# Ones products ahead of the first keys, another split of the gate units, and more places for weight units

### What is the reference?

```python
xn = rmsnorm(x, norm_gain)                                   # 2048 wide
rq, rk, rv, rg, sq, sk, sv, sg, gr, gs = project(xn, w_in)   # one combined projection
o_ret = retention(rope(rq), rope(rk), rv)                    # 8 heads, chunkwise, with a state
o_sb  = stick_breaking(sq, sk, sv, bias)                     # 8 heads, strictly causal
ret_branch = GN(o_ret) * gain * silu(rg)
sb_branch  = o_sb * silu(sg)
merged = sigmoid(gr) * (ret_branch @ w_ret_proj) + sigmoid(gs) * (sb_branch @ w_sb_proj)
y = rmsnorm(x + merged @ w_out, final_norm_gain)
# also returned: keys and values of stick breaking, retention states
```

### Which lines change?

TensorE makes 38 products of ones, 128x128, before the first keys. Of the 56 gate units 20 instead of 28 come ahead of the x-times-attention tiles, and 36 between them: three behind each of the first ten tiles and two behind the next three. The splits of the moving operands and of x move forward accordingly, and the third gate unit is issued ahead of the last unit of the keys. Nine places are new: one where the queries lay, two in the gate buffer, four inside AP (each as four strips between the columns of AP that are still needed), and X places and XG places are listed for more units. SyncE waits for the use of each such region, one by one. The bias-like buffers BT and GAINB move so that they free those places; GpSimd waits for each tile before it writes that tile's sample columns.

```diff
-X_SPLIT = (24, 26)
-W_SPLIT = (10, 14, 18, 22)
+X_SPLIT = (18, 19)
+W_SPLIT = (10, 12, 14, 16)
...
-XN_BEFORE = (None, 3, 9, 15)
+XN_BEFORE = (None, 3, 12, 22)
...
+WARM = 38
...
-UNITS_AFTER = 2 * (3,) + 11 * (2,) + 3 * (0,)
+UNITS_AFTER = 10 * (3,) + 3 * (2,) + 3 * (0,)
...
+LATE_RAW = ((0, (1, ZE0, QT0, GT0)), (1, (1, ZE0, ZZ0, QT0, GT0)), (6, (1, ZE0, ZZ0, X0, GT0)), (8, (1, ZE0, ZZ0, X0)),
+            (9, (1, ZE0, X0, X1)), (11, (1, X0, X1)))
+LATE_HIGH = (0, 2, 3)
+SV_RAW = (X2, 1, X0, X1, 0, 2, 3, X3)
...
-AHEAD, AHEAD_OF = 2, U_K[13]
-QUEUE = list(range(AHEAD_OF)) + [U_GATE + n for n in range(AHEAD)] + list(range(AHEAD_OF, U_GATE)) \
-    + list(range(U_GATE + AHEAD, UNITS))
+AHEAD = {U_K[13]: (U_GATE, U_GATE + 1), U_K[HEADS]: (U_GATE + 2,)}
+QUEUE = [v for u in range(UNITS) if not U_GATE <= u < U_GATE + 3 for v in (*AHEAD.get(u, ()), u)]
...
     if u < U_LATE:
-        return [1, 2, 0, X2, ZE0, 3]
-    if u < LAST_ZE0:
-        return [0, 1, ZE0]
-    if u < U_SV + 2:
-        return [0, 1]
-    if u < U_SV + 4:
-        return [2, 3]
-    return [0, 1, 2, 3, X3, X2] + [XG0] * (u >= U_RV + RING)
+        return [1, 2, 0, X2, ZE0, 3, QT0]
+    if u < U_SV:
+        tile = next(m for m in range(KT) if u - U_GATE in LATE[m])
+        return list([at for first, at in LATE_RAW if first <= tile][-1])
+    if u < U_SV + N_SV:
+        return [SV_RAW[u - U_SV]]
+    at = [0, 1, 2, 3, X3, X2, X0]
+    if u >= U_RV + 5:
+        at += [XG0]
+    if U_RV + 5 <= u < U_WSB:
+        at += [AP0, AP1, AP2, AP3]
+    if u == U_WRET + 1:
+        return [XG2]
+    if u >= U_WRET + 5:
+        at += [XG2, X1, GT1, XG1]
+    return at
...
-                if u == U_GATE + 16:
+                if u == U_GATE + 12:
...
                     sp.dma_start(XN[:, 0:4, :], xn[:, 0:4, :]).then_inc(S["xn_in0"], 16)
...
+            pe.wait_ge(S["ones_set"], 1)
+            for _ in range(WARM):
+                pe.matmul(PS[:, 7, 0:P], ONES[:, :], ONES[:, :], start=True, stop=True)
 
             first_keys()
...
             for m in range(KT):
-                if m in (11, OWN_TILE):
-                    pool.wait_ge(S["ax_mm"], m + 1)
-                ins = pool.tensor_copy(AP[:, m, :, NP:OWN], XS[:, m:m + 1, :].broadcast_to([P, 2 * H, TS]))
+                pool.wait_ge(S["ax_mm"], m + 1)
+                pool.tensor_copy(AP[:, m, :, NP:OWN], XS[:, m:m + 1, :].broadcast_to([P, 2 * H, TS]))
```

More of the change, by code:

```diff
@@ L99 @@
 S_WOUT = S_WRET + N_WRET
-(X0, X1, X2, X3, XG0, XG1, XG2, XG3, ZE0, ZZ0, VC0, VC1, OUT0, OUT1, OUT2) = range(RING, RING + 15)
+(X0, X1, X2, X3, XG0, XG1, XG2, XG3, ZE0, ZZ0, VC0, VC1, OUT0, OUT1, OUT2, QT0, GT0, GT1, AP0, AP1, AP2, AP3) = range(RING, RING + 22)
 FIRST_RAW = (1, 2, 3, ZZ0, X1, X2, 1, 2, 3)
@@ L108 @@
 GATE_FIRST = (X0, 3, ZE0, 1, 0, XG1, XG2, XG3, 2, X2)
-LAST_ZE0 = U_LATE + sum(UNITS_AFTER[:11])
-AHEAD, AHEAD_OF = 2, U_K[13]
-QUEUE = list(range(AHEAD_OF)) + [U_GATE + n for n in range(AHEAD)] + list(range(AHEAD_OF, U_GATE)) \
-    + list(range(U_GATE + AHEAD, UNITS))
+LATE_RAW = ((0, (1, ZE0, QT0, GT0)), (1, (1, ZE0, ZZ0, QT0, GT0)), (6, (1, ZE0, ZZ0, X0, GT0)), (8, (1, ZE0, ZZ0, X0)),
[4 more added lines that the diff above has]
+QUEUE = [v for u in range(UNITS) if not U_GATE <= u < U_GATE + 3 for v in (*AHEAD.get(u, ()), u)]
 def high_place(u):
@@ L126, in high_place @@
     if u < U_SV:
-        return 2 + (u - U_LATE) % 2
+        return LATE_HIGH[(u - U_LATE) % 3]
     return OUT0 + (u - U_WRET) % 3 if u >= U_WRET else None
@@ L254, in build @@
         XNL = sb("XNL", [P, KT, KEYT * P], xt_at, F32R)
-        BT = sb("BT", [P, H, OWN], xt_at)
-        GAINB = sb("GAINB", [P, H * DV], xt_at + 1728)
+        GAINB = sb("GAINB", [P, H * DV], xt_at + UNIT)
         AP = sb("AP", [P, KT, 2 * H, OWN], ap_at)
@@ L273, in build @@
                      XG2: xg_at + 2 * UNIT, XG3: xg_at + 3 * UNIT, ZZ0: zz_at, ZE0: zz_at + KEYT * ZW, VC0: ap_at,
-                     VC1: ap_at + UNIT}
+                     VC1: ap_at + UNIT, QT0: ap_at + 7296, GT0: gate_at + G_GS, GT1: gate_at + G_RG}
+        assert G_GS == 10 * GW and all(n < 44 for n in range(N_GATE) if SLOT[U_GATE + n] == GT0)
         place_at |= {OUT0 + n: ap_at + 11264 + n * UNIT for n in range(PARTS)}
-        RAW = {p: sb(f"RAW{p}", [P, UNIT], place_at[p]) for p in sorted(set(SLOT))}
-        LOW = {p: sb(f"LOW{p}", [P, UNIT], place_at[p], F32R) for p in sorted(set(SLOT))}
+        SPREAD = (AP0, AP1, AP2, AP3)
+        RAW = {p: sb(f"RAW{p}", [P, UNIT], place_at[p]) for p in sorted(set(SLOT) - set(SPREAD))}
+        LOW = {p: sb(f"LOW{p}", [P, UNIT], place_at[p], F32R) for p in sorted(set(SLOT) - set(SPREAD))}
+        RAWS = {p: sb(f"RAW{p}", [P, 4, 2 * H * OWN], ap_at + n * 4 * 2 * H * OWN)[:, :, 0:GW] for n, p in enumerate(SPREAD)}
+        assert GW <= H * OWN
         HIGH = {p: sb(f"HIGH{p}", [P, UNIT], place_at[p], F32R) for p in sorted({p for p in HIGH_AT if p is not None})}
-        assert LAST_ZE0 <= U_SV and sum(UNITS_AFTER[:11]) <= LAST_ZE0 - U_LATE and place_at[ZE0] - ap_at >= 11 * 2 * H * OWN
+        assert all(place_at[p] - ap_at >= 2 * H * OWN * (m + 1) for m in range(KT) for n in LATE[m]
+                   for p in (SLOT[U_GATE + n],) if p in (ZE0, ZZ0, QT0))
         QN = [sb(f"QN{n}", [P, QG, D], mov_at + n * MOVW) for n in range(2)]
@@ L310, in build @@
         SH = sb("SH", [P, DV], mov_at + 3072)
+        BT = sb("BT", [P, H, OWN], mov_at + 3328)
+        assert 3328 + H * OWN <= KEYT * MOVW
         KEEPT = sb("KEEPT", [P, KEEP_W])
@@ L371, in unit @@
                     sp.wait_ge(S["xs_made"], quarter)
-                if u >= U_GATE and SLOT[u] == X0:
+                if U_GATE <= u < U_LATE and SLOT[u] == X0:
                     sp.wait_ge(S["z_mm"], H)
+                if SLOT[u] == QT0:
+                    sp.wait_ge(S["z_mm"], HEADS)
+                    sp.wait_ge(S["a_made"], KEYT)
+                    sp.wait_ge(S["k_ev"], HEADS + 1)
+                if U_LATE <= u and SLOT[u] == ZZ0:
+                    sp.wait_ge(S["cached_mm"], 1)
+                if U_LATE <= u < U_RVC and SLOT[u] in (X0, X1, X2, X3):
+                    sp.wait_ge(S["ax_mm"], 4 * (1 + (X0, X1, X2, X3).index(SLOT[u])))
                 if U_GATE <= u < U_LATE and SLOT[u] == ZE0:
@@ L379, in unit @@
                     sp.wait_ge(S["z_ret"], H)
-                if SLOT[u] in (X3, X2) and u >= U_SV:
-                    sp.wait_ge(S["ax_mm"], KT)
                 if SLOT[u] == XG0:
                     sp.wait_ge(S["w_used"], U_RV)
+                if SLOT[u] == GT0:
+                    sp.wait_ge(S["w_used"], U_GATE)
+                if SLOT[u] in (AP0, AP1, AP2, AP3):
+                    sp.wait_ge(S["w_used"], U_RVC)
+                if u >= U_WRET and SLOT[u] == XG2:
+                    sp.wait_ge(S["sn_mm"], 4)
+                if u >= U_WRET and SLOT[u] == XG1:
+                    sp.wait_ge(S["ret_back"], 1)
+                if u >= U_WRET and SLOT[u] in (X1, GT1):
+                    sp.wait_ge(S["ret_branch"], 1)
                 if u < U_GATE:
@@ L390, in unit @@
                     src = w_all[u - 1 - (2 if u >= U_RV else 0)]
-                sp.dma_start(RAW[SLOT[u]][:, :], src).then_inc(S[f"raw_in{SLOT[u]}"], 16)
+                if SLOT[u] in SPREAD:
+                    to, src = RAWS[SLOT[u]], src.rearrange("p (s x) -> p s x", s=4)
+                else:
+                    to = RAW[SLOT[u]][:, :]
+                sp.dma_start(to, src).then_inc(S[f"raw_in{SLOT[u]}"], 16)
             for u in QUEUE:
@@ L413, in _ @@
                     sp.dma_start(v_head, KTB[HEADS % 2][:, 0:SEQ]).then_inc(S["v_out"], 16)
-                if u == U_SV + RING + 1:
-                    sp.wait_ge(S["ax_mm"], KT)
+                if u == U_RVC + 1:
                     sp.dma_start(ST[:, :, :], state).then_inc(S["state_in"], 16)
+                    sp.wait_ge(S["w_used"], U_SV + 1 + SV_RAW.index(X1))
                     sp.dma_start(GAINB[0:OWN, :], gn_gain.broadcast_to([OWN, H * DV])).then_inc(S["gn_in"], 16)
@@ L447, in next_unit, with value_block @@
                 pe.wait_ge(S[f"raw_in{SLOT[u]}"], 16 * NTH[u])
-                return RAW[SLOT[u]]
+                return RAWS[SLOT[u]] if SLOT[u] in SPREAD else RAW[SLOT[u]]
+            def value_block(w, u, k):
+                if SLOT[u] in SPREAD:
+                    return w[:, k // 2, k % 2 * DV:(k % 2 + 1) * DV]
+                return w[:, k * DV:(k + 1) * DV]
             def rows(bank, k0, first, last, lhs):
@@ L769, in _ @@
                 for half in range(2):
+                    u = nu[0]
                     w = next_unit()
@@ L772, in _ @@
                         mm = pe.matmul(PS[0:OWN, 4 + h // 2, h % 2 * DV:(h % 2 + 1) * DV], AP[:, half * 8 + k, H + h, :],
-                                       w[:, k * DV:(k + 1) * DV], start=half == 0 and k == 0, stop=half == 1 and k == 7)
```

(2 more changed lines are left out.)

### Where does the old version spend its time?

The page is one execution under the profiler, slowest core; times in us unless marked ns, Lnnn a source line. Parts: engine busy times, 40 slices in busy tenths (PEclk is TensorE's granted clock), DMA queues, the critical chain, the costliest instruction groups (busy, mean ns, idle before and its releaser), DMA issues.

```text
span 777.1 us, 10324 instructions; the slowest of 8 cores (767.0 to 777.1 us)
## 1 busy us (share of the span) xinstructions
PE 747.0 (96%) x4384; PEld 565.5 (73%) x4384; DVE 445.5 (57%) x462; ACT 342.6 (44%) x336; POOL 28.4 (4%) x48
## 2 busy tenths in 40 slices
PE   3999999999999999989999999999999999999995
PEld 2958888999999996545576777778986663466653
DVE  3865443334695656768657776654022114699985
ACT  5733333333311125657636887876000000367655
POOL 0420000002000000000020000010000000000000
PEclk9999999999999999999999999999999999999999
DMA  8997355545251327999937576456999769899992
GB/s 256 319 298 202 137 178 187 189 162 178 108 217 56 109 108 234 320 344 339 331 147 257 211 272 214 163 213 247 306 352 332 278 248 304 305 318 339 342 346 94
DMA packets 28474, 185.71 MB, mean 239 GB/s; under 512 B 3468, under 2 KB 4236, under 8 KB 7092
## 3 DMA queue, kind: packets, MB, share of 16 engines
q1 hardware_dynamic: 25372, 176.47, 66.6%
q10 hardware_dynamic: 1872, 4.39, 1.7%
q0 software_dynamic: 1184, 4.20, 1.5%
HBM read 180.85 MB, written 4.19 MB: 238 GB/s over the span
## 4 chain that ended last, share of the span: by engine, by line
PE 77%; DMA 13%; DVE 4%; ACT 3%; SPq 1%; issue 0%; ACTq 0%; DVEq 0%
PE PS L490 15%; DMA RAW<-w_all 12%; PE PS L471 8%; PE PS L494 7%; PE PS L772 7%; PE PS L467 7%; PE PS L468 7%; PE PS L707 7%; PE PS L454 4%; DVE LOW L1084 4%; PE PS L721 4%; ACT HIGH L845 2%; PE PS L559 2%; DMA XT<-xt 1%; PE PS L523 1%; PE PS L514 1%
## 5 line engine op out<-in xcount | busy, mean ns | idle before, releaser
L1084 DVE TENSOR_TENSOR LOW<-RAW,HIGH 128x2048 fp32r<-128x2048 f32 x119 | 269.7, 2289 | 116.4 <-ACT HIGH L845 115.5
L845 ACT ACTIVATE HIGH<-RAW 128x2048 fp32r<-128x2048 f32 x119 | 225.9, 1914 | 158.4 <-DMA RAW<-w_all 88.9
L467 PE MATMUL PS<-HIGH,OWNH 128*72 128x512 f32 x280 | 111.4, 398 | 3.3 <-ACT HIGH L845 3.1
L468 PE MATMUL PS<-HIGH,OWNL 128*72 128x512 f32 x280 | 111.0, 396 | 0.0
L490 PE MATMUL PS<-XGH,HIGH 128*128 128x260 f32 x480 | 99.0, 288 | 0.0
L490 PE MATMUL PS<-XGL,HIGH 128*128 128x260 f32 x480 | 97.2, 284 | 0.0
L471 PE MATMUL PS<-LOW,OWNH 128*72 128x512 f32 x280 | 78.2, 401 | 4.3 <-DVE LOW L1084 4.2
L490 PEld LDWEIGHTS PS<-XGH,HIGH 128*128 128x128 f32 x480 | 74.6, 191 | 0.5
L490 PEld LDWEIGHTS PS<-XGL,HIGH 128*128 128x128 f32 x480 | 74.8, 191 | 0.0
L471 PEld LDWEIGHTS PS<-LOW,OWNH 128*72 128x72 f32 x280 | 37.9, 143 | 36.4 <-DVE LOW L1084 15.5
L467 PEld LDWEIGHTS PS<-HIGH,OWNH 128*72 128x72 f32 x280 | 39.7, 142 | 30.2 <-issue 4.8
(11 more groups left out here) (205 smaller groups left out, 871.5 us busy)
## 6 DMA issues: line engine op xcount, KB each, us to landing
RAW<-w_all SPq DMA_DIRECT2D x152, 1024.0 KB, 9.2
XN<-xn SPq DMA_DIRECT2D x4, 1024.0 KB, 9.2
XT<-xt SPq DMA_DIRECT2D x3, 1040.0 KB, 17.7
RAW<-w_own SPq DMA_DIRECT2D x3, 1024.0 KB, 13.8
k_new<-KTB ACTq DMA_DIRECT2D x8, 260.0 KB, 6.7
XT<-xt SPq DMA_DIRECT2D x2, 520.0 KB, 10.3
DEC<-decay_tab ACTq DMA_DIRECT2D x1, 1024.0 KB, 5.9
ST<-state SPq DMA_DIRECT2D x1, 1024.0 KB, 13.3
```

The lines of the kernel that those rows point to most:

```text
L467: pe.matmul(bank[0:OWN, :], high[:, k0 + j, :], wh[:, cols], start=first and j == 0, stop=False)
L468: pe.matmul(bank[0:OWN, :], low[:, k0 + j, :], wh[:, cols], start=False, stop=False)
L845: act.activation(high_part(n)[:, :], RAW[SLOT[u]][:, :], ACT.Copy).then_inc(S["hi_made"], 1)
L1084: dve.tensor_tensor(LOW[slot][:, :], RAW[slot][:, :], high_part(n)[:, :].bitcast(F32), ALU.subtract)\
```

### How long did it take before?

| what | value |
|---|---|
| time before, median of three | 778.57 us (778.13 to 818.92) |
| the profiled execution's own time | 778.88 us |
| its span on the slowest core | 777.1 us (the others from 767.0) |
| TensorE busy | 747.0 us, 96% of the span |
| VectorE, ScalarE busy | 445.5 us (57%), 342.6 us (44%) |
| moved by DMA | 185.71 MB, mean 239 GB/s |
| chain that ended last | TensorE 77%, DMA 13%, VectorE 4%, ScalarE 3% |
| last product of the keys ends (chain of waits) | 294.38 us |
| last weight unit of the program lands (chain of waits) | 758.11 us, after a piece of 15.68 us from 742.43 us |
| TensorE busy from 750 to 777 us | 18.85 us |

### Faster or slower?

New time over old: 0.991, so faster.

The changed kernel takes 772.16 us (median of four, 771.77 to 772.4), beside 778.57 us of the kernel before (median of three, 778.13 to 780.25): a ratio of 0.991, with a 95% interval of 0.989 to 0.993. The profiled execution took 772.27 us; its slowest core spans 770.5 us instead of 777.1, the fastest 763.9 instead of 767.0.

The account below looks back on a forecast made before the run. TensorE was taken to bound nearly the whole kernel, except the start, the early gate units and the end. Gains of 2.8 + 4.7 + 1 + 2 = 10.5 us gave 768 us; likeliest 767 us, between 759 and 774.

Parts of the forecast that it names:

- The likeliest class: Whole kernel: time within 2% of the kernel before, chance 0.74; faster by over 2% 0.22, slower by over 2% 0.04.
- the start: First key products, 17.36 to 24.02 us: products of ones bring TensorE to its later pace, saving about 2.8 us.
- the trade: Eight gate units move from the load-bound early stage to the tiles: 26.7 us saved, 22 paid, net 4.7 us.
- the waits among the tiles: Among the x-times-attention tiles: more places may remove 1 us of waits.
- The way to slower that was feared: Among the tiles: ScalarE falls behind with three units per tile, 2 us more on each of ten, about 788 us.
- The end: Last unit, landing at 758.1 us after a wait on DMA: earlier issue gives about 2 us.

### Why was the prediction right in its time and wrong in its terms?

The forecast was 767 us, between 759 and 774; 772.16 was measured, inside the range and 5 us above the likeliest. The likeliest class, within 2%, is the one that came. The terms add up to a gain of 10.5 us, and 6.4 came: the start and the trade gave less than forecast, the waits among the tiles more, and a loss came in that was not forecast. That the time lies in the range is in part luck, as these misses do not all have the same sign.

**The main cause.** The gain comes from the gate units: on the slowest core the early ones end 25.6 us sooner after the keys (90.6 to 65.0 us) because eight of 28 are gone, and the tiles, which take these eight, are only 19.7 us longer (147.9 to 167.6): net 5.9 us of the 6.6 by which the spans of the slowest cores differ, 4.9 us in the median of the cores. Two things share these 4.9 us about evenly. With 28 early units and all else changed, a die near full clock took, in the median of its cores, 88.9 us for the early units and 145.3 for the tiles, 234.2 in all; the changed kernel takes 64.3 and 167.6, 231.9; the kernel before 89.0 and 147.8, 236.7. So the division is worth 2.3 us and the new places, with which the waits for loads are gone from the tiles, 2.5 us. On one other chip, with 28 and with 20 early units on the same die, the division came out at 2.2 us (24.5 saved, 22.3 paid).

**The trade of eight units was right as a mechanism, and its net came to half.** The prediction moved eight gate units from the early stage to the tiles, with 26.7 us saved and 22 paid, net 4.7. In the medians 24.6 us were saved, and 167.6 minus 145.3 = 22.3 paid where neither side waits: net 2.3. Both terms were nearly right, but their difference is small beside them. Part of the miss is a misreading: the unit that ends at 321.8 us in the kernel before is the ninth of the early units and not the tenth, so the 63.3 us behind it stand for 19 units and a load of x, 3.17 us per MiB instead of 3.33, and the same sum would have given 25.3 us saved. The mechanism rested on the right reading: the early stage goes at the pace of loads (329 GB/s at a DMA share of 1.00 after, 339 before), the tiles at TensorE's. With 28 early units and all new places the early stage took 88.9 us against 89.0, so more places did not speed it up. The Trainium skill, "DMA: Bandwidth & Descriptors", section Specifications, gives about 358 GB/s as one core's share of HBM; the 319 to 343 GB/s of this stage in the traces, over stretches of 25 us, lie just below. The way to slower that was feared, ScalarE falling behind with three units per tile, did not come: the tiles took 167.6 us on every core, and TensorE was busy 167.00 of 167 us.

**The waits among the tiles were mis-sized:** 1 us forecast, 2.5 measured.

**The start is the step that failed.** The prediction gave 2.8 us to the 38 products of ones, because the first groups of key products took up to 2.10 us where 0.96 is the later pace, and because "what follows on TensorE has no wait long enough to swallow it". The first keys end no earlier: at 41.37 us instead of 41.30 on the slowest cores, at 39.4 instead of 39.2 in the median. On the slowest core of the changed kernel the ones do bring the clock up (eight products at 17 us take 1.23 us instead of 2.10), but TensorE then waits for the high and the low part of x. It had no waits there before because it was slow. The chain of before could not show that second chain, but the load of x and ScalarE's and VectorE's work on it were in the same trace.

The 2.8 us were also no price for the whole chip. They were read on the slowest core, one of two that were slow from 17 to 20 us (12 key products each); the other six made 22 to 28 without any ones. And with the ones three of eight cores were slow in that stretch (11 to 18 products), as their granted clock, up behind the ones, had fallen back to 0.50 for all or most of it; why these three, no run shows. With the ones left out on another chip, the first keys ended at 41.1 us in the median of its better die, and at 41.0 with them. Counted from where ScalarE takes up the second quarter of x, the ones saved 1.5 to 2.1 us on the two of these four cores that were slow without them, and nothing on the two others.

**One loss was not foreseen,** and whether the change has a part in it is not shown. Near 75 us TensorE's granted clock falls for a moment from full to half (2.4 to 1.2 GHz) on some cores, behind the small products of the scores. On the slowest core the next 64 products take 9.38 us before and 10.46 after, where later such groups take 7.84:

```profile
77.79 9.38 PE PS L490 x64
```

```profile
78.21 10.46 PE PS L536 x64
```

With the small products just ahead of them (eight take 1.23 us instead of 0.85) that makes the 1.5 us by which the slowest core's keys end later. In the two profiled executions five cores of the changed kernel and two of the kernel before had it. On the better die of another chip two of four cores had it with the ones and two of four without them.

**The end** was forecast at 2 us: 2.6 on the slowest core, whose chain held a wait for a load of 15.7 us before and holds none after, but 0.8 in the median. With the old places put back for the units from the retention values on, and nothing else, two cores near full clock took 91.5 and 92.1 us for this stage, with waits of 0.5 and 0.8 us, beside 90.3 and 90.6 us without a wait on the same die with the new places. So the late places do it, and are worth 1.2 to 1.5 us where TensorE runs near full clock; at a granted clock of 0.94 and below no difference was left.

### What carries over to other kernels?

Moving work from a stage bound by loads to one bound by an engine gains only the difference of the two prices (24.6 us against 22.3 here), and the engine's price follows the clock: at a granted clock near 0.82 it was 25.3 against 25 to 26, and the gain was gone. A slow stretch of one engine without waits says nothing of what becomes of it when it is faster: look in the same trace when its inputs would have been ready. Read a saving on several cores, not on the slowest alone: here the slow start that was to be mended was that of two cores in eight.

### What did the runs show of the hardware that was not expected?

A granted clock of 0.81 lengthens these products by less than its inverse: eight key products of 260 columns take 1.07 us there and 0.96 at full clock, 11% more. The Trainium skill, "TensorE: Matmul & The Clock Gate", section Seeing it yourself, tells of a current limiter that holds a whole die at 13/16 of the clock, a third state beside 1.2 and 2.4 GHz. The level agrees with the stretches at 0.81; that the whole die goes together does so only roughly: on one die, from 20 to 23 us, two cores had a clock of 0.87 and 0.86, and a third one 1.00. The stretches differ by chip and die: the first chip's eight cores had a mean clock of 0.986 to 0.996 with TensorE 96 to 98% busy, while on another chip, with the kernel before, one die stood at 0.84 and the other at 0.98 to 0.99 in six of seven executions.

The clock that the ones bring up does not always last. On three of the eight cores of the changed kernel, behind waits for x and for the low part of the first unit, the granted clock was below full already in the stretch from 14 to 17 us (0.62, 0.81 and 0.72), and it was full again in the one from 23 to 27 us.
